# HGRN2 scores and outputs of a head pair: in one stretch behind a projection block, or in two pieces inside it

### What is the reference?

```python
proj = (h @ w_in[l]).astype(f32)
z, xbc, dt_raw, q_raw, f_raw, i_raw, g_raw = jnp.split(proj, split_idx, axis=-1)
...
scores = jnp.einsum('bcthd,bcshd->bchts', qe_rel, ke_rel)
scores = jnp.where(mask, scores, 0.0)
o_intra = jnp.einsum('bchts,bcshv->bcthv', scores, v)
contrib = jnp.einsum('bcshd,bcshv->bchdv', kd, v)
decay = jnp.exp(b_last[:, :, 0])[..., None]
s_prev = chunk_state_scan(decay, contrib)
o_inter = jnp.einsum('bcthd,bchdv->bcthv', q * jnp.exp(b), s_prev)
o = (o_intra + o_inter).reshape(Bsz, L, HG_HEADS, HG_VAL_HEAD)
```

### What was edited?

The scores of all four time tiles are issued behind step `k = 7` of their block, and both parts of the outputs behind step `k = 7` of theirs; the waits ahead of them move along.

```diff
-SCORES_AT = ((), (), (), (0, 1), (), (2, 3), (), ())
-SCORES_FROM = 3
+SCORES_AT = ((), (), (), (), (), (), (), (0, 1, 2, 3))
+SCORES_FROM = 7
...
                         if n in (10, 12, 14, 16) and k == SCORES_FROM:
                             hg_scores_ready((n - 10) // 2)
-                        if n in (11, 13, 15, 17) and k == 6:
+                        if n in (11, 13, 15, 17) and k == KD - 1:
                             hg_outs_before_ready((n - 11) // 2)
                         last = products(bank(n % 3), w % NS, k - k0, h_tile(k), k == 0, k == KD - 1)
...
-                        if n in (11, 13, 15, 17) and k == 4:
+                        if n in (11, 13, 15, 17) and k == KD - 1:
                             hg_outs_inside((n - 11) // 2)
-                        if n in (11, 13, 15, 17) and k == 6:
                             hg_outs_before((n - 11) // 2)
```

### Where does the old version spend its time?

The page is one execution under the profiler, slowest core; times in us unless marked ns, Lnnn a source line. Parts: engine busy times, 40 slices in busy tenths (PEclk is TensorE's granted clock), DMA queues, the critical chain, the costliest instruction groups (busy, mean ns, idle before and its releaser), DMA issues.

```text
span 2067.7 us, 29158 instructions
## 1 busy us (share of the span) xinstructions
PE 2010.5 (97%) x10684; PEld 1635.7 (79%) x10684; DVE 813.7 (39%) x1274; ACT 659.6 (32%) x903; POOL 849.2 (41%) x362
## 2 busy tenths in 40 slices
PE   8999999979999999999999999999799999999998
PEld 6888888867778888888888888888577778888887
DVE  7322211497786322221142222117868762222112
ACT  4322322333343322222232232224334332232222
POOL 3544444442224344444444444444322244444443
PEclk9999999989999999999999999999899999999999
DMA  4322333221112223233323223322111122222332
GB/s 142 114 101 91 90 101 91 85 72 53 53 61 82 85 98 101 91 94 93 98 93 101 92 93 94 93 87 93 51 63 62 42 92 102 91 95 95 95 93 90
DMA packets 55815, 181.66 MB, mean 88 GB/s; under 512 B 8368, under 2 KB 10416, under 8 KB 55728
## 3 DMA queue, kind: packets, MB, share of 16 engines
q1 hardware_dynamic: 55728, 180.52, 26.9%
HBM read 178.40 MB, written 2.10 MB: 87 GB/s over the span
## 4 chain that ended last, share of the span: by engine, by line
PE 86%; DVE 9%; issue 3%; ACT 1%; DMA 0%; DVEq 0%; SPq 0%; ACTq 0%
PE ps L1209 28%; PE ps L1211 27%; PE ps L1210 27%; DVE acc L826 1%; PE ps L1368 1%; DVE xs L865 1%; DVE lm L1016 0%; PE ps L1485 0%; DVE b L829 0%; PE ps L1409 0%; ACT th L485 0%; PE ps L1224 0%; DVE b L833 0%; DVE t L824 0%; DVE g L813 0%
## 5 line engine op out<-in xcount | busy, mean ns | idle before, releaser
L412 POOL TENSOR_TENSOR wlo<-raw,whi 128x1024 fp32r<-128x1024 f32 x348 | 846.8, 2435 | 1207.4 <-ACT whi L445 645.2
L1209 PE MATMUL ps<-hhi,whi 128*128 128x512 f32 x1840 | 729.8, 397 | 0.0
L1210 PE MATMUL ps<-hlo,whi 128*128 128x512 f32 x1840 | 720.6, 392 | 0.0
L1211 PE MATMUL ps<-hhi,wlo 128*128 128x512 f32 x1840 | 720.3, 391 | 0.0
L1209 PEld LDWEIGHTS ps<-hhi,whi 128*128 128x128 f32 x1840 | 348.7, 190 | 79.4 <-issue 6.9
L1211 PEld LDWEIGHTS ps<-hhi,wlo 128*128 128x128 f32 x1840 | 347.8, 189 | 73.4
L1210 PEld LDWEIGHTS ps<-hlo,whi 128*128 128x128 f32 x1840 | 348.4, 189 | 69.9
L445 ACT ACTIVATE whi<-raw 128x1024 fp32r<-128x1024 f32 x168 | 177.2, 1055 | 369.4 <-PE ps L1211 369.4
L1211 PE MATMUL ps<-ahi,wlo 128*128 128x512 f32 x704 | 277.5, 394 | 0.0
L1209 PE MATMUL ps<-ahi,whi 128*128 128x512 f32 x704 | 277.5, 394 | 0.0
L1210 PE MATMUL ps<-alo,whi 128*128 128x512 f32 x704 | 277.5, 394 | 0.0
(11 more groups left out here) (225 smaller groups left out, 1382.5 us busy)
## 6 DMA issues: line engine op xcount, KB each, us to landing
raw<-in_up SPq DMA_DIRECT2D x168, 512.0 KB, 3.2
raw<-in_mix SPq DMA_DIRECT2D x66, 512.0 KB, 3.2
raw<-in_dn SPq DMA_DIRECT2D x64, 448.0 KB, 3.3
raw<-in_dn SPq DMA_DIRECT2D x32, 512.0 KB, 3.5
raw<-in_lead SPq DMA_DIRECT2D x12, 512.0 KB, 3.4
stage<-in_x SPq DMA_DIRECT2D x4, 512.0 KB, 6.5
out<-stage SPq DMA_DIRECT2D x8, 256.0 KB, 2.9
raw<-in_mix SPq DMA_DIRECT2D x4, 256.0 KB, 2.5
```

The costliest lines, as they stand in the source:

```text
L412: pool.tensor_tensor(wlo[:, q, :], raw[:, q, :], whi[:, q, :].bitcast(F32), ALU.subtract).then_inc(split.sem, 1)
L1209: mm(dst, whi[:, q, s], mh, start=start, stop=False)
L1210: mm(dst, whi[:, q, s], ml, start=False, stop=False)
L1211: return mm(dst, wlo[:, q, s], mh, start=False, stop=stop)
```

### How long did it take before?

| what | value |
|---|---|
| median of 3 runs | 2068.44 us |
| profiled execution, its own time | 2069.41 us |
| its span in the profile | 2067.7 us |
| PE busy | 2010.5 us (97%), 10684 matmuls |
| DVE, ACT, POOL busy | 813.7 us (39%), 659.6 us (32%), 849.2 us (41%) |
| mean granted TensorE clock | 0.986 |
| chain that ended last | PE 86%, DVE 9%, issue 3%, ACT 1% |

### What was expected?

TensorE, busy for 97% of the span, was taken as the bound through its queue in the HGRN2 projection blocks. Fewer breaks (5.6 us) and the vanished masked-scores wait (1.9 us) sum to 7.5 us: 2061 us, range 2057 to 2065.5.

### Faster or slower?

| what | before | after |
|---|---|---|
| median of 9 runs | 2068.73 us | 2062.40 us |
| lowest to highest | 2065.64 to 2070.08 | 2058.29 to 2065.09 |
| profiled execution, its own time | 2069.41 us | 2062.40 us |
| its span | 2067.7 us | 2060.7 us |
| mean granted TensorE clock of it | 0.986 | 0.984 |

What follows compares the result with a forecast made beforehand.

Steps and rivals of the forecast that it cites:

- the 5.6 of the sum: Projection blocks with HGRN2 work: four breaks less per head pair give 0.7 us, with 4 pairs in 2 layers 5.6 us.
- The rival, that only waiting was saved: Projection blocks: engines behind TensorE start earlier at block end, breaks cost nothing; 1.9 us faster, about 2066.8; no chance given.
- the theory: Projection blocks: products giving way to small-array matmuls and coming back cost TensorE about 0.2 us; the change removes 32 such breaks.
- the output block's three breaks: Output block of a head pair: breaks inside, before and at the turn, about 0.20 us each; one left after the change.
- The wait for the masked scores: TensorE waited once per layer, 1.9 us in all; with outputs three products later and VectorE starting earlier, this should vanish.
- VectorE's later start: VectorE's mask waits behind block end for the scores, about 3 us; harmless, as the chain has a 5.5 us block to spare.
- The clock as the strongest way to the other side: Thin matmuls of scores and contributions might lower the clock, some 2 us per 8 score blocks, giving 2077 us; held unlikely.
- step "sum": Whole kernel: 5.6 us from fewer breaks plus 1.9 us from the masked-scores wait, 7.5 us gained.

### Why was the prediction right in its sum, and what its steps left out?

**What bounded the time.** The prediction held that TensorE's queue is what counts in the projection blocks and that a shorter queue is passed on to the end. It was. The projection stretch, from the first transposition of keys to the first SSD sum product, took 75.54 and 76.59 us in the two layers before and 71.85 and 72.87 after, 7.4 us less, and the spans of the two profiled executions differ by 7.0. The medians went from 2068.73 to 2062.40 us, 6.6 us by the ratio of 0.9968 (0.9958 to 0.9978). 2061 had been forecast, 7.5 us less.

**The main cause: fewer breaks.** The kernel became faster because TensorE breaks off its 128 x 128 projection products 32 times less often for the small matmuls of the head pairs. The prediction put such a break at 0.20 us and a head pair, a score block and an output block, at 0.7 us less. A pair in the middle took 17.37 us after and 18.10 before, and 8 times this difference is 5.8 us, against the 5.6 of the sum. With the scores alone moved a pair took 17.65 us, with the outputs alone 17.83, with both joined but left inside their blocks 17.67, and with the changed kernel's scores cut into four pieces 18.05. In the orders that change the score block, one of its breaks is worth 0.19 to 0.22 us. The rival, that only waiting was saved, explains none of the pairs, since the pairs in the middle had no wait. The whole kernel's time bears this out for the scores alone (6.8 us faster), the outputs alone (6.0) and both joined inside (5.2), where waiting alone would have given 1.9. It doesn't for the four pieces: 1.7 us had been expected by breaks, 5.2 (3.1 to 7.2) was measured, and there the theory rests on the stretches of the trace.

**Where the count of breaks was off.** The prediction counted the output block's three breaks alike, at 0.20 us each, and one after. The block gave 0.30 us for two breaks and not 0.40. One of the three, the transpositions of the next pair, is made of 128 x 128 tiles like the products. Before, it started 0.24 us behind a product, with no gap:

```profile
497.49 0.40 PE L1211 MATMUL ps<-hhi,wlo 128*128 128x512 f32 x1
497.73 0.49 PE L1347 MATMUL ps<-ident,ks 128*128 128x128 f32 x3
498.05 0.60 PE L1351 MATMUL ps<-ident,vf 128*128 128x128 f32 x4
```

After the change the 64 x 64 outputs stand ahead of it, and its first group takes 0.38 us instead of 0.32:

```profile
494.17 0.87 PE L1422 MATMUL ps<-qs,hs 64*64 64x128 f32 x12
494.98 0.55 PE L1347 MATMUL ps<-ident,ks 128*128 128x128 f32 x3
495.36 0.60 PE L1351 MATMUL ps<-ident,vf 128*128 128x128 f32 x4
```

So before, the output block had two round trips with a change of shape, 0.20 us each, and one break without, which costs only the 0.08 us on the way out (the product behind the transpositions is followed by the next after 0.31 us, before and after). Now it has one way in with a change of shape (0.09), the 0.06 us at the transpositions and the same way out (0.08). That makes 0.25 of the 0.30 us.

**What a break is.** A single matmul of 32 columns put among the products cost 0.45 us with a 64 x 64 tile and 0.27 with a 128 x 128 one, 160 times over (2140.97 and 2112.18 us against 2068.47). With the small tile its start lay 0.32 us behind the product ahead of it, with the full tile 0.23, as for a product. So the gap on the way in belongs to the change of the array's shape, and by the difference the shape makes 0.18 of the 0.45 us. The way out is another matter: the next distance between products grew by 0.11 us with the small tile and by 0.08 with the full one, so most of it is not the shape; what it is, no run separates. The Trainium skill has a rule for shapes: TensorEngine Tiling (Array Packing), section Tiling Modes, Key Properties, states that "Changing tiling mode (not just tile) drains the TensorE". These traces agree as to a pause of 0.09 us on the way in. But the scores (64 x 32 and 64 x 64 tiles) and the contributions behind them (128 x 64) differ in shape as well, and no gap shows between them.

**The wait for the masked scores.** It was to vanish with its 1.9 us, and it did: the changed kernel's list of waits has no wait at the outputs. Moving it was not enough for that in every order. With both parts joined inside the block, TensorE waited 1.01 us in each layer for the states instead, and with the outputs alone moved 0.34 us.

**VectorE's later start.** The prediction said that the mask would start later relative to block end, without harm. The mask did wait (VectorE was idle for 2.30 us ahead of it in the second pair), and the waits of PE show no stall for the keys or states of a later pair. The mask even starts sooner, at 487.10 us instead of 490.11: 1.96 us of this is the whole pair that starts earlier (478.35 instead of 480.31), the rest is the block's end, which now comes ahead of the scores.

**The clock as the strongest way to the other side.** Had each score block lost some 2 us to the clock, 2077 us would have come. None did. Windows of the changed kernel around the longest stretch of small matmuls (length, busy PE, PEld, DVE, ACT, POOL, clock, DMA share, GB/s):

```profile
480.00:485.00 5.00, 5.00 (x95) 3.89 (x95) 2.61 (x3) 2.21 (x4) 1.07 (x1) 1.00 0.29 105
485.00:490.00 5.00, 5.00 (x146) 4.17 (x123) 2.83 (x9) 1.13 (x3) 2.36 (x1) 1.00 0.27 77
```

The scores and contributions run there from 484.00 to 487.49 us at a granted clock of 1.00, the 2.4 GHz level.

**Where the step "sum" failed.** The forecast gain of 7.5 us came close to the measured 6.6 partly by luck: three items that it left out, 1.6 us gained and 0.7 and 1.5 us lost, nearly cancelled.

First, the wait ahead of the last group sums fell from 5.1 to 3.5 us. In layer 2 of the kernel before, VectorE and GpSimd started together (timeline of DVE and POOL, start us, us, engine, line, operation):

```profile
1625.82 2.39 POOL L412 TENSOR_TENSOR wlo<-raw,whi 128x1024 fp32r<-128x1024 f32 x1 [5.55 <-ACT whi L445]
1625.83 2.92 DVE L1069 TENSOR_TENSOR olo<-b,ohi 128x512 fp32r<-128x512 f32 x1
```

In layer 2 of the changed kernel VectorE was 0.05 us ahead, and its subtraction took 0.69 us:

```profile
1620.36 0.69 DVE L1069 TENSOR_TENSOR olo<-b,ohi 128x512 fp32r<-128x512 f32 x1
1620.41 2.92 POOL L412 TENSOR_TENSOR wlo<-raw,whi 128x1024 fp32r<-128x1024 f32 x1 [5.61 <-ACT whi L445]
```

The three traces with the old order in the projection (the kernel before and both with added FFN matmuls) have the long wait of 3.4 us in layer 2; the five with a new order have it nowhere. It is worth 1.6 us, and it hangs on which of two engines starts first by a few hundredths of a microsecond. The Trainium skill has the mechanism: SBUF — State Buffer, section SBUF: two separate sides, calls the port pair that VectorE and GpSimd share an exclusive lock, kept for a whole instruction by the one that starts first. Both pairs of rows agree: whoever came second took 2.92 us.

Second, a new wait of 0.33 and 0.40 us came at the start of block 17. With the scores alone moved it was 1.0 and 0.5 us; with the scores split or inside their block it did not occur. The profile names GpSimd, but the weights that GpSimd made just then are those of block 20, so the name can't be right. The trace points to the loading of TensorE's own instructions. They come in packets of 16 KB on DMA queue 8: in the SSD part one comes for every 116 to 124 matmuls, whether these take 19 us or 28. The packets just ahead of the wait in layer 1, in the changed kernel from 520 to 521 us and with the scores alone moved from 522 to 523 us (queue, kind: packets, MB, share of 16 engines in 1 us, so 0.96 and 1.49 us):

```profile
q8 instruction: 1, 0.02, 6.0%
```

```profile
q8 instruction: 1, 0.02, 9.3%
```

The first landed at 521.07 us, and TensorE went on at 522.62; the second at 523.92, and TensorE went on at 525.47. All four waits, of 0.33, 0.40, 1.00 and 0.51 us, ended 1.54 to 1.63 us behind such a landing, and the long one is where the packet itself took half a microsecond longer. In the eight layers of the kernels without the wait (before, outputs alone, joined inside, four pieces) the packet had landed 1.71 us or more ahead of the same product. A stretch of small matmuls uses its instructions up fast (146 matmuls in 5 us in the window above), and with the whole stretch right ahead of block 17 TensorE seems to outrun the loading. No run changed the loading alone, and the profile doesn't say which instructions a packet holds, so this is inferred from the times.

Third, the clock behind the head sums. From the first SSD sum product (L1444) to the first outputs that waited for a state (L1471) a layer took either 36.1 or 37.7 us, up to 0.3 less where those outputs had waited before. Before, one layer had the longer time; after, both; the four kernels with other orders, none. The order doesn't settle it: of the two kernels that add FFN matmuls and keep the old order in the projection, the one with 64 x 64 tiles had the longer time in no layer, the one with 128 x 128 tiles in both. In layer 2 the changed kernel's window has a granted clock of 0.83 (the engine was at half its full clock, the 1.2 GHz level, in a third of it):

```profile
1543.00:1563.00 20.00, 20.00 (x93) 16.38 (x93) 15.12 (x29) 6.89 (x16) 3.94 (x2) 0.83 0.16 53
```

With the scores alone moved the same stretch has a clock of 1.00:

```profile
1546.40:1566.40 20.00, 18.73 (x121) 15.22 (x118) 16.93 (x32) 9.82 (x20) 6.50 (x3) 1.00 0.15 53
```

Whether the change made the longer time likelier stays open. The nine runs of the changed kernel range in mean clock from 0.983 (2065.09 us) to 0.988 (2058.29 us).

The clock also moves the start of the stretch. The first score block, behind the wait of 8.9 us for the keys, took from 10.31 us at a granted clock of 0.92 to 11.71 at 0.81 in the six layers that have the old order. So a gain read from the stretch as a whole is good to between 1 and 2 us only.

Within this the terms add up in the projection stretch, both layers together. Changed kernel: 5.8 us of breaks and 1.9 of the wait for the masked scores, less 0.7 at block 17, make 7.0, where 7.4 was measured. Scores alone: 3.6 and 1.9 less 1.5 at block 17 make 4.0 (3.8 measured). Outputs alone: 2.2 and 1.9 less 0.7 for the states make 3.4 (2.1 measured). Joined inside: 3.4 and 1.9 less 2.0 for the states make 3.3 (2.6 measured). Four pieces: 0.4 and 1.9 make 2.3 (2.6 measured). Outside the stretch the changed kernel gained the 1.6 us of the group sums and lost 1.5 of clock, and another 0.5 has no name, which gives its 7.0 between the spans. The sums for whole kernels are looser: the scores alone would have 3.8 in the stretch, 1.6 at the group sums and 1.9 behind the head sums, 7.3 us, where their span is 5.7 shorter and 6.8 (4.3 to 9.5) was measured.

### What carries over to other kernels?

Where TensorE is the bound, count how often its stream changes tile shape, and put the matmuls of small tiles together: each return trip cost 0.2 us here, and joining them inside a block paid about as much per break as joining them behind it. Work with full-size tiles, such as the transpositions here, breaks the products more cheaply, so it doesn't count as a full trip. Look behind a long stretch of small matmuls for a new wait that no engine explains, and compare it with the landing of instruction packets. When several effects of one or two microseconds meet, judge a term by its own stretch in the timeline (17.37 against 18.10 us) and not by the median, in which the clock and port collisions of the same size can hide it, as with the scores in four pieces.

### What did the runs show of the hardware that was not expected?

- An added matmul of 32 columns, fp32 with a full tile, cost TensorE 0.27 us each, though at the pace of the products (512 columns in 0.23 us) its two records are some 14 ns each: 0.14 us of queue, 0.08 in the distance behind the next product, the rest outside the rows shown.
- The nine runs of the changed kernel spread by 6.8 us, more than the change gained, between mean granted clocks of 0.983 and 0.988, about 1.4 us for each thousandth. With both joined inside, ten runs between 0.985 and 0.988 spread by 3.1 us.
- Four waits of TensorE that no engine explains ended 1.54 to 1.63 us behind the landing of a 16 KB instruction packet.
- A VectorE subtraction of two SBUF operands took 2.92 or 0.69 us, depending on whether a GpSimd instruction started 0.01 us ahead of it or 0.05 us behind.
